# Order of 512- and 256-column products in the gate and up projections of four FFN sublayers

## The chip, the core and the metric

The kernel runs on one core of one Trainium2 chip. The metric is the device time of one execution, in microseconds; the median of the runs counts. A NeuronCore's engines work side by side and tell each other of finished work by semaphores: TensorE (PE in the profile; its weight loads are listed apart, as PEld), VectorE (DVE), ScalarE (ACT), GpSimd (POOL) and SyncE (SP), which issues DMAs here.

## The reference

A decoder trunk of two layers on one sequence of 256 tokens, model width 1024, all in float32. Each layer is FFN, token mixer, FFN (sparse attention, NSA, in layer 0; forgetting attention, FoX, in layer 1), which makes six sublayers, numbered 0 to 5; 0, 2, 3 and 5 are FFNs. Each is wrapped in two RMSNorms and added to the residual. What the change touches is the first half of the FFN:

```python
def swiglu(x, w_gate, w_up, w_down):        # 1024x2816, 1024x2816, 2816x1024
    return (jax.nn.silu(x @ w_gate) * (x @ w_up)) @ w_down
```

## The kernel before

Every float32 operand is split into two parts that TensorE multiplies at its fast float32 rate (type fp32r): a high part (the operand rounded) and a low part (what is left). A product is then high x high + high x low + low x high. Weights arrive by DMA in `raw`, a ring of four units of 1 MB; ScalarE writes the high part `whi` (line 530), VectorE the low part `wlo` (line 782).

An FFN has 2816 hidden columns, worked off in 11 chunks of 256. A chunk has three units: gate columns, up columns and down rows. From chunk 2 on the loop of `ffn` on TensorE (lines 1464 to 1500) does, for each chunk c: gate of c into the PSUM banks OB and OB+1, up of c into GB and GB+1, and the down rows of chunk c-2. Before each of them it waits: gate and up for the sums of the chunk before (`gate_sum`, `up_sum`, which free the banks) and for `w_lo`, the low part of their weights; the down rows for the low part of their hidden columns. Chunks 0 and 1 are done apart, at the opening of the sublayer, and the last three chunks' down rows at its close.

Gate and up are both done by `twin_features` (line 1225). A unit of weights is 1024 x 256: eight row blocks k of 128, times two halves a of 128 columns. The activations lie as `xhl[:, k, 2, 256]`, high part and low part side by side. For each half a, in its own PSUM bank:

- eight high products, one per k: the 128x128 block of `whi` is the stationary operand, and the 512 columns of `xhl` (both parts) are streamed past it. Columns 0 to 255 of the bank take high x high, columns 256 to 511 take high x low;
- then eight low products, one per k: the block of `wlo` is stationary, and only the 256 columns of the activations' high part (`xhi`) are streamed; they add to columns 0 to 255.

```python
for k in range(KT):
    mm(ps[:, bank + a, 0:2 * S], wh[:, k, cols], xhl[:, k, :, :]..., k == 0, False)
for k in range(KT):
    last = mm(ps[:, bank + a, 0:S], wl[:, k, cols], xhi[:, k, :], False, k == KT - 1)
```

So each product has its own weight load, and TensorE's order is eight highs, eight lows, eight highs, eight lows, and then the next unit. `unit_done` is raised once, behind the last low of the unit; ScalarE and VectorE then join the two column groups of the banks (lines 578, 582, 855, 864), and SyncE issues the load of the unit four further on into the ring (line 339).

Other products that the prediction reads: the down rows (`rows`, line 1348; `hhi`, `hlo` are the hidden columns) are 24 products of 512 columns; `tokens` (line 1209) makes products of 256 columns with 128-column weights; `gates` (line 1503) makes products of 256 columns with weights of 32 columns in the FoX sublayer. The attention projections also use `twin_features` (line 1660), as do chunk 1's gate and up in sublayer 0 (lines 1483 and 1487). All matrix products are issued from one line, `mm` at 1182, so the trace is read by the names of the tiles: `ps<-xhl,whi` with 512 columns is a high product, `ps<-xhl,wlo` with 256 a low one.

Of the kernel before, what the change touches and what calls it, by code (L numbers as in the profile page):

```python
# [30 lines left out]
P = 128  # L31
D = 1024
S = 256
KT = D // P
# [21 lines left out]
U0 = [sum(UNITS[k] for k in KINDS[:s]) for s in range(len(KINDS))]  # L56
NUNITS = sum(UNITS[k] for k in KINDS)
NSUB = len(KINDS)
FFN_OF = {0: 0, 2: 1, 3: 2, 5: 3}
WHICH = [(0, 0), None, (0, 1), (1, 0), None, (1, 1)]  # L60
NORM = [(0, 0), (0, 2), (0, 4), (1, 0), (1, 2), (1, 4)]
# [2 lines left out]
PARTED = [0, 1]  # L64
for n in range(1, NSUB):
    PARTED += [U0[n] + 1, U0[n] + 2]
# [52 lines left out]
def trunk(nc, x, norm_g, w_gate, w_up, w_down, rel_bias, nsa_in, cmp_pe, cmp_w1, cmp_b1, cmp_w2,  # L119
          nsa_out, fox_in, fox_bf, fox_out, consts, onehots, out, scratch):  # L120
    with ExitStack() as ctx:
        def sb(name, shape, dt=F32):
            return ctx.enter_context(nc.sbuf_tensor(name, shape, dt))

        def sem(name):
            return ctx.enter_context(nc.semaphore(name))
# [7 lines left out]
        xhl = sb("xhl", [P, KT, 2, S], F32R)  # L134
        xhi, xlo = xhl[:, :, 0, :], xhl[:, :, 1, :]
# [57 lines left out]
        bf = sb("bf", [32, 1])  # L193
        ss = sb("ss", [P, 4 * NSUB])
        ss_half = sb("ss_half", [P, 4 * NSUB])
        ms_half = sb("ms_half", [P, 4 * NSUB])
        ms = sb("ms", [P, 4 * NSUB])
        rstd = sb("rstd", [P, 4 * NSUB])
        half = sb("half", [P, 1])
# [9 lines left out]
        ps = ctx.enter_context(nc.psum_tensor("ps", [P, 8, 512], F32))  # L209
        ident = cst[:, C_ID:C_ID + P]  # L210
        YB, GB, UB, OB, MB = 0, 4, 5, 6, 7
# [6 lines left out]
        w_hi, w_lo, unit_done = sem("w_hi"), sem("w_lo"), sem("unit_done")  # L218
# [54 lines left out]
        def gate_unit(u0, c):  # L273

            return u0 + (0 if c == 0 else 2 if c == 1 else 3 * c - 2)

        def down_unit(u0, c):
            return u0 + 6 + 3 * c - (c > 8) * 2 * (c - 8)
# [242 lines left out]
        def _(act):  # L521
# [85 lines left out]
            def ffn(s):  # L607
                f, u0 = FFN_OF[s], U0[s]

                def columns(c):  # L610
                    gate_cross_out(f, u0, c)
                    hi(gate_unit(u0, c) + 3)
                    silu(f, u0, c)
                    up_cross_out(f, u0, c)
                if s == 0:
                    hi(u0 + 2)
                    silu(f, u0, 0)
                    hi(u0 + 3)
                else:
                    silu(f, u0, 0)  # L620
                hidden_hi(f, u0, 0)
                hi(u0 + 4)
                columns(1)
                if s == 0:
                    act.wait_ge(gw_in, 16 * 3)
                    nc.scalar.activation(ghi[:, :, :], gw, ACT.Copy).then_inc(ghi_ready, 1)
                for c in range(2, NCH - 1):
                    hidden_hi(f, u0, c - 1)
                    hi(down_unit(u0, c - 2))
                    columns(c)  # L630
                    hi(gate_unit(u0, c + 1) + 1)
                hidden_hi(f, u0, NCH - 2)
                hi(u0 + 30)
                columns(NCH - 1)
                hi(u0 + 32)
                hidden_hi(f, u0, NCH - 1)
                hi(u0 + 33)
# [140 lines left out]
        def _(dve):  # L778
# [99 lines left out]
            def ffn(s):  # L878
                f, u0 = FFN_OF[s], U0[s]

                def columns(c):
                    gate_add(f, c)
                    lo(gate_unit(u0, c) + 3)
                    product(f, u0, c)
                if s == 0:
                    lo(u0 + 2)
                    product(f, u0, 0)
                    lo(u0 + 3)
                else:
                    lo(u0 + 3)  # L890
                    product(f, u0, 0)
                hidden_lo(f, 0)
                lo(u0 + 4)
                columns(1)
                if s == 0:
                    dve.wait_ge(ghi_ready, 1)
                    nc.vector.tensor_tensor(glo[:, :, :], gw, ghi[:, :, :].bitcast(F32), ALU.subtract).then_inc(glo_ready, 1)

                    dve.wait_ge(pre_mm, 1)
                    nc.vector.tensor_copy(smallT[:, :], ps[:, YB + 1, 0:36])  # L900
                    nc.vector.tensor_copy(vec[:, :], ps[0:H, YB + 1, 64:64 + SCORES]).then_inc(pre_evac, 1)
                for c in range(2, NCH - 1):
                    hidden_lo(f, c - 1)
                    lo(down_unit(u0, c - 2))
                    columns(c)
                    lo(gate_unit(u0, c + 1) + 1)
                hidden_lo(f, NCH - 2)
                lo(u0 + 30)
                columns(NCH - 1)
                hidden_lo(f, NCH - 1)  # L910
                lo(u0 + 32)
# [268 lines left out]
        def _(pe):  # L1180
            def mm(out_, l, r, start, stop):
                return nc.tensor.matmul(out_, l, r, start=start, stop=stop)  # L1182
# [8 lines left out]
            def wcols(slot):  # L1191
                return [w[:, slot, :].rearrange("p (k n) -> p k n", k=KT) for w in (whi, wlo)]
# [29 lines left out]
                if TT - 1 in tiles:  # L1222
                    last.then_inc(unit_done, 1)

            def twin_features(u, bank, between=None):


                pe.wait_ge(w_lo, u + 1)
                wh, wl = wcols(u % RING)
                for a in range(2):  # L1230
                    if a == 1 and between:
                        between()
                    cols = slice(a * P, (a + 1) * P)
                    for k in range(KT):
                        mm(ps[:, bank + a, 0:2 * S], wh[:, k, cols], xhl[:, k, :, :].rearrange("p b n -> p (b n)"), k == 0, False)
                    for k in range(KT):
                        last = mm(ps[:, bank + a, 0:S], wl[:, k, cols], xhi[:, k, :], False, k == KT - 1)
                last.then_inc(unit_done, 1)

            def twin_high(u, bank, t, before={}):  # L1240
# [211 lines left out]
            def setup():  # L1452

                pe.wait_ge(small_in, 32)
                pe.wait_ge(cst_in, 16)
                nc.tensor.transpose(ps[:, YB + 1, 0:36], small[:, :], cst[0:36, C_ID:C_ID + 36])
                pe.wait_ge(tab_in, 32)
                pe.wait_ge(oh_in, 16)
                mm(ps[0:H, YB + 1, 64:64 + SCORES], tab[:, :], back, True, True).then_inc(pre_mm, 1)

            def next_T(s):
                return (lambda: transpose_input(s + 1, 0)) if s + 1 < NSUB else None

            def ffn(s):
                f, u0 = FFN_OF[s], U0[s]

                def product_T():

                    pe.wait_ge(prod_ready, NCH * f + 1)
                    for a in range(2):  # L1470
                        for t in range(TT):
                            last = nc.tensor.transpose(ps[:, PTB, a * S + t * P:a * S + (t + 1) * P],
                                                       prod_sb[:, t * UC + a * P:t * UC + (a + 1) * P], ident)
                    last.then_inc(prodT_mm, 1)

                def left_of(c):
                    if c == NCH - 1:
                        return lambda k: (xhi[:, k, :], xlo[:, k, :])
                    return lambda k: (hhi[:, c % 2, k, :], hlo[:, c % 2, k, :])

                if s == 0:
                    open_sublayer(s)
                    twin_features(u0 + 2, OB, product_T)
                else:
                    open_sublayer(s, product_T)
                if s == 0:
                    twin_features(u0 + 3, GB)
                    setup()
                for c in range(2, NCH):
                    pe.wait_ge(gate_sum, (NCH - 1) * f + c - 1)  # L1490
                    twin_features(gate_unit(u0, c), OB)
                    pe.wait_ge(up_sum, (NCH - 1) * f + c - 1)
                    twin_features(gate_unit(u0, c) + 1, GB)
                    if c < NCH - 1:
                        if s == 0 and c == 2:
                            pe.wait_ge(pre_evac, 1)
                        pe.wait_ge(hlo_ready, NCH * f + c - 1)
                        u = down_unit(u0, c - 2)
                        rows(u, u % RING, left_of(c - 2), c == 2)
                close_sublayer(u0 + 30, [left_of(c) for c in range(NCH - 3, NCH)],  # L1500
                               lambda i: pe.wait_ge(hlo_ready, NCH * f + NCH - 2 + i), next_T(s), 0)
# [145 lines left out]
            for s, kind in enumerate(KINDS):  # L1647
                u0 = U0[s]
# [34 lines left out]
                if kind == "nsa":  # L1683
# [36 lines left out]
                    for k in range(3, 9):  # L1720
# [4 lines left out]
                        if k == 5:  # L1725
                            pe.wait_ge(gate_ready, 1)
                            for t in range(TT):
                                last = nc.tensor.transpose(ps[:, NGB, S + 48 * t:S + 48 * (t + 1)], gateT[:, t * P:(t + 1) * P], cst[0:48, C_ID:C_ID + 48])
# [40 lines left out]
```

## Time and profile before

| what | value |
|---|---|
| runs | 1025.02, 1025.35, 1028.08 us; median 1025.35 |
| span of the profiled execution, first to last instruction | 1022.4 us |
| that execution's own time, with what lies around the span | not given by the page; median of the runs less this span: 2.95 us |
| TensorE matmul busy / weight loads busy | 1010.1 us (99%) / 866.0 us (85%) |
| VectorE / ScalarE / GpSimd busy | 638.3 (62%) / 518.8 (51%) / 119.1 us (12%) |
| HBM read | 185.99 MB, 183 GB/s over the span |

The span is that of one execution under the profiler, the runs are others. Matmuls are pipelined and their ends are modelled: the matmul that is listed with 0.40 us is followed by the next one long before these are over. A busy share of 99% therefore says that TensorE always has a product under way, not that it couldn't go faster. In a list in order of time the first column is the start of a group of like instructions, and the count stands at the end of the line, so a pace can be read from two starts and the count between them. Starts are printed to 0.01 us.

### The profile page before, as it was taken

How to read it: one execution, taken by the hardware profiler on the slowest of the kernel's cores; microseconds unless marked ns; L12 is line 12 of the kernel's file. 1: busy time of each engine (PE TensorE's matmuls, PEld its weight loads, DVE VectorE, ACT ScalarE, POOL GpSimd, SP SyncE). 2: the span in 40 equal slices, each digit the busy share in tenths (PEclk: the TensorE clock that was granted, in tenths of full speed). 3: DMA queues.
4: the chain of work that ended last, by engine and by line, in shares of the span. 5: the costliest groups of instructions: out<-in, count | busy, mean ns of one | idle time of the engine just before them, and what ended most of it. 6: DMA issues, size and time to landing. Idle time of an engine off the chain costs nothing.

```text
span 1022.4 us, 14363 instructions
## 1 busy us (share of the span) xinstructions
PE 1010.1 (99%) x5979; PEld 866.0 (85%) x5979; DVE 638.3 (62%) x761; ACT 518.8 (51%) x712; POOL 119.1 (12%) x213
## 2 busy tenths in 40 slices
PE   8999999999999999999999999999999999999997
PEld 7888888898667998888889888888988689888886
DVE  5656565747686765655576655556548776555654
ACT  5544445644564554454464444445556665454442
POOL 0000000213263300000030000001103320000000
PEclk9999999999999999999999999999999999999999
DMA  9767775577403275565556565655674336655651
GB/s 260 251 205 251 233 236 197 174 226 235 137 1 124 83 247 176 195 195 179 202 166 224 188 202 175 200 193 178 210 254 166 114 103 210 202 183 188 204 174 74
DMA packets 138424, 189.58 MB, mean 185 GB/s; under 512 B 7442, under 2 KB 120439, under 8 KB 138360
## 3 DMA queue, kind: packets, MB, share of 16 engines
q1 hardware_dynamic: 133734, 172.83, 52.2%
q0 software_dynamic: 4480, 15.77, 4.6%
q8 instruction: 47, 0.77, 0.3%
q14 instruction: 17, 0.14, 0.0%
q10 hardware_dynamic: 146, 0.07, 0.0%
HBM read 185.99 MB, written 1.09 MB: 183 GB/s over the span
## 4 chain that ended last, share of the span: by engine, by line
PE 94%; POOL 2%; DVE 2%; DMA 1%; ACT 1%; issue 1%; DVEq 0%; POOLq 0%; ACTq 0%
PE ps L1182 90%; PE ps L1594 2%; PE ps L1407 1%; POOL ms L417 1%; DMA kvN<-kvN 1%; POOL rstd L419 0%; ACT work L556 0%; POOL ms_half L413 0%; DMA res<-in_x 0%; DVE normed L839 0%; DVE res L823 0%; DVE work L936 0%; DVE probT_buf L955 0%; POOL work L450 0%; ACT work L645 0%
## 5 line engine op out<-in xcount | busy, mean ns | idle before, releaser
L782 DVE TENSOR_TENSOR wlo<-raw,whi 128x2048 fp32r<-128x2048 f32 x145 | 332.6, 2294 | 127.8 <-ACT whi L530 127.7
L1182 PE MATMUL ps<-xhl,whi 128*128 128x512 f32 (+1 forms) x1664 | 387.5, 376 | 0.0
L1182 PEld LDWEIGHTS ps<-xhl,whi 128*128 128x128 f32 x1664 | 287.1, 189 | 49.8 <-issue 2.8
L530 ACT ACTIVATE whi<-raw 128x2048 fp32r<-128x2048 f32 x150 | 286.3, 1909 | 27.8 <-DMA raw<-in_fox_w_in 10.4
L1182 PEld LDWEIGHTS ps<-xhl,wlo 128*128 128x128 f32 x1536 | 207.9, 190 | 13.8
L1182 PE MATMUL ps<-xhl,wlo 128*128 128x256 f32 x1536 | 213.1, 282 | 0.0
L1182 PE MATMUL ps<-whi,xhl 128*128 128x256 f32 (+1 forms) x640 | 131.9, 319 | 0.1
L1182 PE MATMUL ps<-whi,hhi 128*128 128x512 f32 x320 | 124.9, 390 | 0.0
L1182 PE MATMUL ps<-wlo,hhi 128*128 128x512 f32 x320 | 124.9, 390 | 0.0
L1182 PE MATMUL ps<-whi,hlo 128*128 128x512 f32 x320 | 124.5, 389 | 0.0
L1182 PEld LDWEIGHTS ps<-whi,xhl 128*128 128x128 f32 x640 | 100.7, 191 | 9.8 <-issue 2.9
L413 POOL TENSOR_SCALAR ms_half<-ss_half 128x1 f32<-128x1 f32 x22 | 15.8, 720 | 614.0 <-ACT work L556 614.0
L1182 PE MATMUL ps<-wlo,xhl 128*128 128x256 f32 (+1 forms) x320 | 84.2, 316 | 0.0
L605 ACT ACTIVATE hhi<-work 128x512 fp32r<-128x512 f32 x36 | 22.8, 633 | 107.3 <-PE ps L1182 99.0
L578 ACT ACTIVATE work<-ps 128x512 f32<-128x512 f32 x40 | 23.9, 597 | 100.1 <-PE ps L1182 100.0
L582 ACT ACTIVATE work<-ps 128x512 f32<-128x512 f32 x40 | 23.9, 597 | 94.1 <-PE ps L1182 94.1
L1182 PEld LDWEIGHTS ps<-whi,hlo 128*128 128x128 f32 x320 | 60.1, 188 | 12.8
L1182 PEld LDWEIGHTS ps<-whi,hhi 128*128 128x128 f32 x320 | 60.2, 188 | 11.6
L1182 PEld LDWEIGHTS ps<-wlo,hhi 128*128 128x128 f32 x320 | 60.2, 188 | 11.1
L864 DVE TENSOR_TENSOR work<-work,ps 128x512 f32<-128x512 f32 x40 | 27.5, 688 | 51.5 <-ACT work L582 51.4
L1182 PEld LDWEIGHTS ps<-wlo,xhl 128*128 128x128 f32 x320 | 55.4, 191 | 3.5
L855 DVE TENSOR_TENSOR work<-work,ps 128x512 f32<-128x512 f32 x40 | 27.5, 687 | 44.1 <-ACT work L578 44.1
(173 smaller groups left out, 776.4 us busy)
## 6 DMA issues: line engine op xcount, KB each, us to landing
raw<-in_ffn_w_down SPq DMA_DIRECT2D x44, 1024.0 KB, 4.9
raw<-in_ffn_w_gate SPq DMA_DIRECT2D x40, 1024.0 KB, 5.4
raw<-in_ffn_w_up SPq DMA_DIRECT2D x40, 1024.0 KB, 5.4
raw<-in_fox_w_in SPq DMA_DIRECT2D x10, 1024.0 KB, 5.4
raw<-in_nsa_w_in SPq DMA_DIRECT2D x8, 1024.0 KB, 5.5
big<-in_nsa_cmp_w POOLq DMA_DIRECT2D x8, 512.0 KB, 6.5
raw<-in_nsa_w_out SPq DMA_DIRECT2D x4, 1024.0 KB, 5.6
raw<-in_fox_w_out SPq DMA_DIRECT2D x4, 1024.0 KB, 4.9
```

Of the source, the lines that this page charges most:

```text
L413: nc.gpsimd.tensor_scalar(ms_half[:, i:i + 1], ss_half[:, i:i + 1], scale / D, eps, ALU.mult, ALU.add).then_inc(half_mean, 1)
L417: nc.gpsimd.tensor_scalar(ms[:, i:i + 1], ss[:, i:i + 1], scale / D, eps, ALU.mult, ALU.add).then_inc(mean_ready, 1)
L530: nc.scalar.activation(whi[:, u % RING, :], raw_of(u), ACT.Copy).then_inc(w_hi, 1)
L578: nc.scalar.activation(silu_sb.rearrange("p (a n) -> p a n", a=2), cross_of(OB), ACT.Copy).then_inc(gate_cross, 1)
L582: nc.scalar.activation(up_sb.rearrange("p (a n) -> p a n", a=2), cross_of(up_bank(f, c)), ACT.Copy).then_inc(up_cross, 1)
L605: nc.scalar.activation(dst, src.rearrange("p (a n) -> p a n", a=2), ACT.Copy).then_inc(hhi_ready, 1)
L782: nc.vector.tensor_tensor(wlo[:, u % RING, :], raw_of(u), whi[:, u % RING, :].bitcast(F32), ALU.subtract).then_inc(w_lo, 1)
L855: nc.vector.tensor_tensor(v, v, main_of(OB), ALU.add).then_inc(gate_sum, 1)
L864: nc.vector.tensor_tensor(v, v, main_of(up_bank(f, c)), ALU.add).then_inc(up_sum, 1)
L1182: return nc.tensor.matmul(out_, l, r, start=start, stop=stop)
L1407: last = nc.tensor.transpose(ps[:, YB + 2 * t + b, k * P:(k + 1) * P], normed[:, t, (4 * b + k) * P:(4 * b + k + 1) * P], ident)
L1594: last = nc.tensor.transpose(ps[:, GB + a, k * P:(k + 1) * P], prob[b][:, a, k * P:(k + 1) * P], ident)
```

## The change

`twin_features` gets an `order`. With a number, each half's eight highs and eight lows are done in groups: that many highs, then the lows of the same k, then the next group; eight (the default, `KT`) is the order of before. With `"across"`, the eight highs of half 0 come first, then alternately a low of half 0 and a high of half 1, and last the eight lows of half 1. The chunks from 2 on use 1 in sublayer 0, 2 in sublayer 2, 4 in sublayer 3 and "across" in sublayer 5. Which products there are, their operands, banks and semaphores stay.

```diff
+ORDER = {0: 1, 2: 2, 3: 4, 5: "across"}
...
-            def twin_features(u, bank, between=None):
+            def twin_features(u, bank, between=None, order=KT):
 
 
                 pe.wait_ge(w_lo, u + 1)
                 wh, wl = wcols(u % RING)
+
+                def high(a, k):
+                    mm(ps[:, bank + a, 0:2 * S], wh[:, k, a * P:(a + 1) * P], xhl[:, k, :, :].rearrange("p b n -> p (b n)"), k == 0, False)
+
+                def low(a, k):
+                    return mm(ps[:, bank + a, 0:S], wl[:, k, a * P:(a + 1) * P], xhi[:, k, :], False, k == KT - 1)
+
+                if order == "across":
+                    for k in range(KT):
+                        high(0, k)
+                    for k in range(KT):
+                        low(0, k)
+                        high(1, k)
+                    for k in range(KT):
+                        last = low(1, k)
+                    last.then_inc(unit_done, 1)
+                    return
                 for a in range(2):
                     if a == 1 and between:
                         between()
-                    cols = slice(a * P, (a + 1) * P)
-                    for k in range(KT):
-                        mm(ps[:, bank + a, 0:2 * S], wh[:, k, cols], xhl[:, k, :, :].rearrange("p b n -> p (b n)"), k == 0, False)
-                    for k in range(KT):
-                        last = mm(ps[:, bank + a, 0:S], wl[:, k, cols], xhi[:, k, :], False, k == KT - 1)
+                    for k0 in range(0, KT, order):
+                        for k in range(k0, k0 + order):
+                            high(a, k)
+                        for k in range(k0, k0 + order):
+                            last = low(a, k)
                 last.then_inc(unit_done, 1)
...
                 for c in range(2, NCH):
                     pe.wait_ge(gate_sum, (NCH - 1) * f + c - 1)
-                    twin_features(gate_unit(u0, c), OB)
+                    twin_features(gate_unit(u0, c), OB, None, ORDER[s])
                     pe.wait_ge(up_sum, (NCH - 1) * f + c - 1)
-                    twin_features(gate_unit(u0, c) + 1, GB)
+                    twin_features(gate_unit(u0, c) + 1, GB, None, ORDER[s])
```

## Rows read from the trace of the kernel before

**Rows 1.** The page's busy times, and the chain that ended last, by line.
```profile
PE 1010.1 (99%) x5979; PEld 866.0 (85%) x5979; DVE 638.3 (62%) x761; ACT 518.8 (51%) x712; POOL 119.1 (12%) x213
...
PE ps L1182 90%; PE ps L1594 2%; PE ps L1407 1%; POOL ms L417 1%; DMA kvN<-kvN 1%; POOL rstd L419 0%; ACT work L556 0%; POOL ms_half L413 0%; DMA res<-in_x 0%; DVE normed L839 0%; DVE res L823 0%; DVE work L936 0%; DVE probT_buf L955 0%; POOL work L450 0%; ACT work L645 0%
```

**Rows 2.** Waits of TensorE, the longest two: us in total, times, longest.
```profile
PE ps L1182 <- DMA gain_row<-in_norm_g: 2.2, 1, 2.2
PE ps L1594 <- DVE probT_buf L955: 1.3, 3, 0.6
```

**Rows 3.** Busy times by stretch: FFN chunks of sublayers 0 and 5.
```profile
core 0: us, PE busy (x) PEld busy (x) DVE busy (x) ACT busy (x) POOL busy (x), PEclk, DMA share, GB/s
36.00:195.50 159.50, 159.50 (x836) 136.94 (x835) 96.05 (x78) 77.82 (x77) 11.17 (x17) 1.00 0.68 225
...
850.20:1016.00 165.80, 165.80 (x889) 143.53 (x888) 97.04 (x74) 78.53 (x76) 1.01 (x3) 1.00 0.55 180
```

**Rows 4.** Timeline of TensorE in sublayer 0: start us, us, what.
```profile
42.09 2.00 PE L1182 MATMUL ps<-xhl,whi 128*128 128x512 f32 x8
43.93 1.12 PE L1182 MATMUL ps<-xhl,wlo 128*128 128x256 f32 x8
44.88 2.00 PE L1182 MATMUL ps<-xhl,whi 128*128 128x512 f32 x8
...
47.68 0.40 PE L1182 MATMUL ps<-whi,hhi 128*128 128x512 f32 x1
47.91 0.40 PE L1182 MATMUL ps<-wlo,hhi 128*128 128x512 f32 x1
48.15 0.39 PE L1182 MATMUL ps<-whi,hlo 128*128 128x512 f32 x1
48.38 0.40 PE L1182 MATMUL ps<-whi,hhi 128*128 128x512 f32 x1
48.61 0.39 PE L1182 MATMUL ps<-wlo,hhi 128*128 128x512 f32 x1
48.84 0.39 PE L1182 MATMUL ps<-whi,hlo 128*128 128x512 f32 x1
...
52.92 0.39 PE L1182 MATMUL ps<-whi,hlo 128*128 128x512 f32 x1
53.15 1.98 PE L1182 MATMUL ps<-xhl,whi 128*128 128x512 f32 x8
54.96 1.11 PE L1182 MATMUL ps<-xhl,wlo 128*128 128x256 f32 x8
55.91 2.00 PE L1182 MATMUL ps<-xhl,whi 128*128 128x512 f32 x8
```

**Rows 5.** Timeline of TensorE, two short windows inside the lows from 54.96.
```profile
55.07 0.52 PE L1182 MATMUL ps<-xhl,wlo 128*128 128x256 f32 x3
...
55.55 0.52 PE L1182 MATMUL ps<-xhl,wlo 128*128 128x256 f32 x3
```

**Rows 6.** Timeline of TensorE, NSA opening: first of 48 products, and the next run.
```profile
208.71 0.28 PE L1182 MATMUL ps<-whi,xhl 128*128 128x256 f32 x1
...
214.47 2.08 PE L1182 MATMUL ps<-xhl,whi 128*128 128x256 f32 x16
```

**Rows 7.** Timeline of TensorE, FoX gates (32-column weights): 20 products from first to last.
```profile
739.51 0.39 PE L1182 MATMUL ps<-xhl,ghi 128*32 128x256 f32 x2
...
741.78 0.28 PE L1182 MATMUL ps<-xhl,glo 128*32 128x256 f32 x1
```

**Rows 8.** Timeline of VectorE, low parts of weights; TensorE's first uses, sublayer 0.
```profile
55.88 2.29 DVE L782 TENSOR_TENSOR wlo<-raw,whi 128x2048 fp32r<-128x2048 f32 x1 [1.12 <-ACT whi L530]
61.34 2.29 DVE L782 TENSOR_TENSOR wlo<-raw,whi 128x2048 fp32r<-128x2048 f32 x1 [1.12 <-ACT whi L530]
67.33 2.29 DVE L782 TENSOR_TENSOR wlo<-raw,whi 128x2048 fp32r<-128x2048 f32 x1 [0.79 <-ACT whi L530]
...
64.29 0.40 PE L1182 MATMUL ps<-whi,hhi 128*128 128x512 f32 x1
69.76 1.98 PE L1182 MATMUL ps<-xhl,whi 128*128 128x512 f32 x8
```

**Rows 9.** Groups of weight loads: the lows' (busy us, mean ns of one).
```profile
L1182 PEld LDWEIGHTS ps<-xhl,wlo 128*128 128x128 f32 x1536 | 207.9, 190 | 13.8
```

## The prediction

> **What bounds the kernel now.** I read the page's busy times and its chain of waits first [rows 1]. TensorE's matmuls are busy 1010.1 of 1022.4 us, and the chain that ended last lies 90% on line 1182, the one line from which nearly every product is issued. TensorE's own list of waits [rows 2] has no FFN entry: its longest is 2.2 us at the start. Inside the FFN sublayers it waits for nobody. The busy times by stretch [rows 3] say the same: in each of the four stretches (the first and last are shown) the matmul busy time equals the stretch, with the granted clock at 1.00, the 2.4 GHz level. So what counts is how soon one product may start after the one before it, its slot. A busy time or a mean duration doesn't show that, because products overlap; differences of starts do.
>
> The starts [rows 4] give four slots. A high product (512 columns) in a long run of highs takes 18 steps from 48.84 to 52.92, 226.7 ns each. The eight highs from 53.15 to 54.96, which follow highs, keep that pace (1.81 us). Eight highs that follow lows need more: 42.09 to 43.93 is 1.84 us, and in the down rows, which also follow lows, the first five take 1.16 us (47.68 to 48.84) instead of 1.133. So coming from lows to highs loses some 27 ns, spread over five highs: one loses up to 8, two 17 (0.47 us to 48.15), four 23 (0.93 us to 48.61).
>
> A low product (256 columns) takes 0.95 us for eight (54.96 to 55.91). Inside the run [rows 5] four steps from 55.07 to 55.55 take 0.48 us, 120 ns each; the first step, 54.96 to 55.07, takes only 0.11. Other 256-column products in a row with 128-column weights also go at 120: 48 of them from 208.71 to 214.47 [rows 6]. But where the weights have 32 columns [rows 7], 20 steps from 739.51 to 741.78 take 113.5 ns each. The streamed operand is as long there, only the weight load is shorter. So I read 113.5 as the price of streaming 256 columns and 120 as that of loading 128 columns of weights, which is what a run of lows waits for. The first low of a run has its successor's load started on an idle loader, after a whole high, and goes at 0.11: streaming is what is left.
>
> One a-half of a unit, eight highs and eight lows, therefore costs 2.795 us now (42.09 to 47.68 is two of them). A sublayer has 36 such halves (nine chunks, two units, two halves): 100.6 us of its some 165.
>
> **The change, part by part.** It removes and adds nothing: the same 8+8 products per half, the same banks, semaphores, waits and DMAs; only TensorE's order inside a unit differs. Chunks 0 and 1, the projections and the down rows stay. Each unit still signals after its last low, so nobody who waits for it is moved past anything. A sublayer that ends earlier needs its weights earlier, by under 0.3 us per chunk of 16.6. The low parts are there in time: VectorE's three splits of a chunk end at 58.17, 63.63 and 69.62 [rows 8], the first two are used from 64.29 and 69.76 on, the third by the up unit two halves (5.6 us) after that, at 75.3: 5.7 us or more ahead each time. That cover hides the supply at no cost; if it were gone, TensorE would wait for the splits.
>
> Low slots first. Now a run of eight costs 0.1135 + 7 x 0.120 = 0.9535 us. A low directly behind a high goes at 0.1135, another one behind it at 0.120.
> - Sublayer 0 (one by one): 8 x 0.1135 = 0.908, 0.0455 less per half, x36 = -1.64 us.
> - Sublayer 2 (two by two): four at 0.1135, four at 0.120 = 0.934; -0.0195 x36 = -0.70.
> - Sublayer 3 (four by four): two at 0.1135, six at 0.120 = 0.947; -0.0065 x36 = -0.23.
> - Sublayer 5 (across): a unit has eight lows between highs and eight at the end: 0.908 + 0.9535 against 1.907; -0.0455 x18 units = -0.82.
> Together -3.4 us.
>
> High slots: no row shows a high behind a single low, or behind two or four. Lower end: the loss of 27 ns after every run of lows disappears, since a steady alternation settles as the long runs do: -0.027 x36 in each of three sublayers, and in the fourth 0.053 x18: -3.8 us. Upper end: every change from low to high costs again what the first highs of [rows 4] lose. One by one 8 x 8.3 = 67 ns a half against 27, +0.040 x36 = +1.4; two by two 4 x 17, also +1.4; four by four 2 x 23 = 47, +0.7; across 27 + 8 x 8.3 against 53, +0.040 x18 = +0.7: +4.3 us. I take the middle, +0.2: a shorter run of lows should leave a smaller loss, but there are more of them, and the rows give no reason to lean to one end.
>
> Sum: -3.4 + 0.2 = -3.2 us. The profiled execution would go from its span of 1022.4 to 1019.2; the page gives no time around the span, the median of the runs, 1025.35, is 2.95 above it, and that stays. Forecast: 1022.1 us.
>
> Here a rule speaks against the change. The row first: with 128 columns of weights a low in a run takes 120 ns, with 32 columns 113.5 [rows 6, 7]. The Trainium skill, page "TensorE: Matmul & The Clock Gate", section "LDWEIGHTS (loading the stationary operand)", gives a load as columns over 1.2 GHz, an estimate of 107 ns for 128 columns, and its section "Back-to-back issue gap" gives 256/2.4 + 2.5 = 109 ns for a low alone; by these two figures a load hides under a low, order would not matter, and the sum would be 0 instead of -3.2. The trace disagrees by 6.5 ns per low, and the measurement decides.
>
> **The rivals.** (0.3% of the time, 3.1 us, is about what a measurement of this kernel can tell from no change.)
>
> Rival 1, everything settles: highs at 226.7 behind any low. -3.4 - 3.8 = -7.2, 1018.1 us. For it: every long run of one kind in rows 4 to 7 settles to one pace. Against it: the loss after lows is there each time lows end, and the new orders make lows end more often.
>
> Rival 2, the loss repeats in full at each change: -3.4 + 4.3 = +0.9, 1026.3 us, no change that can be told. For it: the first highs behind lows lose it at two different places of rows 4. Against it: no row shows it after so short a run.
>
> Rival 3, the order doesn't matter: each product hides exactly the load of its successor, and the loader sets 120 ns for any low, while the highs stay as they are. The lows then lose their one cheap first slot, under 10 ns per half, and the time is 1025.4 to 1026.2. Against it: the first low of a run [rows 5], which hides such a load in 0.11. This is also where the rule above would lead.
>
> Rival 4, slower: a high's weights have only one low to load under, and that load is late. Then every low takes 120 (+0.0065 x36 in three sublayers, x18 in the last, together +0.8) and every high behind it starts with the full loss (+4.3): +5.1 us, 1030.5. It decides where eight alternating pairs take more than 2.82 us, against 2.795 now (3.1 us over the 144 halves is 0.02 each). For it: weight-load records last 190 ns on average [rows 9], longer than a low. Against it: such records overlap in a run of lows, which goes at 120.
>
> **How the numbers follow.** Chances: forecast 0.40, rival 1 0.28, rival 2 0.19, rival 3 0.05, rival 4 0.08. The forecast's own spread (-1.5 to -5) lies a little more than half beyond 0.3%: 0.22 of its 0.40. Faster: 0.22 + 0.28 = 0.50. Within 0.3%: 0.18 + 0.19 + 0.05 = 0.42. Slower: 0.08. The range reaches from rival 1 with 0.7 us for the spread of runs, 1017.4, to rival 2 with a little, 1026.6. Only rival 4 and the tails are left out.
>
> **What would show it.** In the profile of after, a half of sublayer 0 should take about 2.75 us, one of sublayer 2 and 3 about 2.78, and a unit of sublayer 5 about 5.55; low slots behind a high at 0.11, and TensorE still waiting for nothing in the FFN. A half at 2.72 in sublayer 0 means rival 1, at 2.79 rival 2 or 3, over 2.82 rival 4. The forecast is wrong if low slots behind single highs stay at 0.12, if highs behind single lows are not between 226 and 236 ns, or if TensorE begins to wait for weights.

## The result, and the profile after

The changed kernel takes 1027.22 us (median of 20 runs, 1026.24 to 1030.94) against 1025.34 for the kernel before (20 runs beside it). The ratio is 1.0022, 95% interval 1.0013 to 1.0030: 1.3 to 3.1 us more. Forecast were 1022.1 us, range 1017.4 to 1026.6. The profiled execution's span went from 1022.4 to 1025.8 us.

The page's busy times and its chain by line, of the changed kernel (line numbers are one or more higher than before), answer to [rows 1]:

```profile
PE 1012.1 (99%) x5979; PEld 863.7 (84%) x5979; DVE 638.2 (62%) x761; ACT 518.7 (51%) x712; POOL 118.8 (12%) x213
...
PE ps L1183 90%; PE ps L1612 2%; PE ps L1425 1%; DMA kvN<-kvN 1%; POOL ms L418 1%; POOL rstd L420 1%; DVE normed L840 1%; ACT work L557 0%; POOL ms_half L414 0%; DVE res L824 0%; DMA res<-in_x 0%; DVE work L937 0%; DVE probT_buf L956 0%; ACT work L563 0%; POOL work L451 0%
```

Waits of TensorE in the changed kernel, the longest three and the one for weights, which answer to [rows 2]:

```profile
PE ps L1183 <- DMA gain_row<-in_norm_g: 2.3, 1, 2.3
PE ps L1183 <- DMA kvN<-kvN: 2.1, 1, 2.1
PE ps L1612 <- DVE probT_buf L956: 1.3, 3, 0.6
...
PE ps L1183 <- DVE wlo L791: 0.5, 1, 0.5
```

Busy times by stretch in sublayers 0 and 5, answering to [rows 3] (columns as there):

```profile
36.00:195.50 159.50, 159.50 (x830) 135.66 (x831) 94.55 (x75) 76.88 (x76) 11.14 (x17) 1.00 0.69 225
...
853.00:1019.00 166.00, 166.00 (x888) 143.06 (x887) 97.04 (x74) 78.10 (x75) 1.01 (x3) 1.00 0.56 180
```

TensorE's one wait for weights is 0.5 us at the opening of sublayer 0, before the first changed product. Inside these stretches it is busy throughout, as before, its clock is granted in full, and the first stretch's 159.5 us hold 830 matmuls in place of 836. So the time inside the chunks went into the slots. Not all of the 3.4 us between the two spans is theirs: the wait for `kvN`, in the attention of sublayer 1, was shorter in the profile of before.

```profile
PE ps L1182 <- DMA kvN<-kvN: 0.9, 1, 0.9
```

It lasts 0.9 to 2.9 us in the profiles of the full kernels, whatever their order. What the change does is therefore read from the chunks. The timeline of TensorE in sublayer 0 (order 1; first column: start in us):

```profile
55.20 0.40 PE L1183 MATMUL ps<-xhl,whi 128*128 128x512 f32 x1
55.44 0.28 PE L1183 MATMUL ps<-xhl,wlo 128*128 128x256 f32 x1
55.55 0.40 PE L1183 MATMUL ps<-xhl,whi 128*128 128x512 f32 x1
55.79 0.28 PE L1183 MATMUL ps<-xhl,wlo 128*128 128x256 f32 x1
55.91 0.40 PE L1183 MATMUL ps<-xhl,whi 128*128 128x512 f32 x1
56.15 0.28 PE L1183 MATMUL ps<-xhl,wlo 128*128 128x256 f32 x1
56.26 0.40 PE L1183 MATMUL ps<-xhl,whi 128*128 128x512 f32 x1
56.50 0.28 PE L1183 MATMUL ps<-xhl,wlo 128*128 128x256 f32 x1
...
57.32 0.40 PE L1183 MATMUL ps<-xhl,whi 128*128 128x512 f32 x1
```

Highs take 0.24 us here, lows 0.11 or 0.12. From 55.20 to 57.32 are six pairs, 353 ns each; eight highs and eight lows of [rows 4] took 2.795 us, 349 a pair. In sublayer 2 (order 2) four pairs from 387.01 to 388.40 take 1.39 us, 348 each:

```profile
387.01 0.40 PE L1183 MATMUL ps<-xhl,wlo 128*128 128x256 f32 x2
...
388.40 0.40 PE L1183 MATMUL ps<-xhl,wlo 128*128 128x256 f32 x2
```

How long a chunk takes is read from the down rows' first products, eight chunks apart. The first and the last such start in sublayers 0 and 2:

```profile
47.24 0.40 PE L1183 MATMUL ps<-whi,hhi 128*128 128x512 f32 x1
181.59 0.40 PE L1183 MATMUL ps<-whi,hhi 128*128 128x512 f32 x1
381.09 0.40 PE L1183 MATMUL ps<-whi,hhi 128*128 128x512 f32 x1
513.80 0.40 PE L1183 MATMUL ps<-whi,hhi 128*128 128x512 f32 x1
```

134.35 / 8 = 16.79 us and 132.71 / 8 = 16.59 us. In the same way, and with all starts between, the mean slots of each kind of product over these eight chunks (from each product's start to the next one's):

| | highs, ns | lows, ns | down rows, ns | chunk, us |
|---|---|---|---|---|
| before, each sublayer | 229.2 | 119.1 | 227.8 | 16.613 |
| after, 0 (order 1) | 236.0 | 116.8 | 229.3 | 16.793 |
| after, 2 (order 2) | 232.8 | 115.2 | 227.2 | 16.589 |
| after, 3 (order 4) | 231.6 | 118.4 | 228.5 | 16.684 |
| after, 5 (across) | 232.5 | 117.9 | 227.8 | 16.680 |

Nine chunks each: +1.62 - 0.22 + 0.64 + 0.60 = +2.6 us, in the measured interval. Split by kind (288 highs, 288 lows, 216 down products a sublayer): the lows gained 2.3 us (0.66 + 1.12 + 0.20 + 0.35), the highs lost 4.6 (1.96 + 1.04 + 0.69 + 0.95), the down rows lost 0.3. In sublayer 0 the slots repeat every three pairs: the highs take 233, 241 and 236 ns, the lows behind them 117, 120 and 113. The question is what the highs lose their time to.

### The profile page after: what moved, and what is told of

Read it like the earlier page. It is cut to its first block, busy times and chain, and to the rows that moved or that the text cites. A ratio compares the mean times of both kernels' runs of the same rounds, so it can differ in the third digit from the quotient of the medians.

```text
span 1025.8 us, 14363 instructions
## 1 busy us (share of the span) xinstructions
PE 1012.1 (99%) x5979; PEld 863.7 (84%) x5979; DVE 638.2 (62%) x761; ACT 518.7 (51%) x712; POOL 118.8 (12%) x213
## 4 chain that ended last, share of the span: by engine, by line
PE 93%; DVE 2%; POOL 2%; DMA 1%; ACT 1%; issue 1%; DVEq 0%; POOLq 0%; ACTq 0%
PE ps L1183 90%; PE ps L1612 2%; PE ps L1425 1%; DMA kvN<-kvN 1%; POOL ms L418 1%; POOL rstd L420 1%; DVE normed L840 1%; ACT work L557 0%; POOL ms_half L414 0%; DVE res L824 0%; DMA res<-in_x 0%; DVE work L937 0%; DVE probT_buf L956 0%; ACT work L563 0%; POOL work L451 0%
## 5 line engine op out<-in xcount | busy, mean ns | idle before, releaser
L1183 PE MATMUL ps<-xhl,whi 128*128 128x512 f32 (+1 forms) x1664 | 457.5, 379 | 0.0
L1183 PEld LDWEIGHTS ps<-xhl,whi 128*128 128x128 f32 x1664 | 279.8, 189 | 43.8 <-issue 2.8
L1183 PE MATMUL ps<-xhl,wlo 128*128 128x256 f32 x1536 | 296.2, 281 | 0.0
L1183 PEld LDWEIGHTS ps<-xhl,wlo 128*128 128x128 f32 x1536 | 250.3, 189 | 23.3
```

## The experiments

### Is it the pattern alone: one order everywhere

```diff
-ORDER = {0: 1, 2: 2, 3: 4, 5: "across"}
+ORDER = {0: 2, 2: 2, 3: 2, 5: 2}
```

That is order 2 everywhere. A second kernel has `{0: 1, 2: 1, 3: 1, 5: 1}`, order 1 everywhere.

> Order 2 in all four FFN sublayers. In the changed kernel the chunk of sublayer 2 (order 2) takes 16.59 us against 16.61 before. If a pattern's cost belongs to the pattern alone, every chunk of all four sublayers takes 16.59, and the total falls by 36 x 0.02 = 0.8 us against before, which a timing can hardly tell. If it depends on the sublayer (its neighbours, its data), the chunks of sublayers 0, 3 and 5 differ from 16.59.

Measured: chunks of 16.587 to 16.589 us in all four sublayers; ratio to before 0.9994 (0.9983 to 1.0005), which the runs can't tell from no change.

> Order 1 in all four FFN sublayers. In the changed kernel the chunk of sublayer 0 (order 1) takes 16.79 us against 16.61. If the cost belongs to the pattern: 36 chunks x 0.18 = +6.5 us against before, a ratio of 1.0063, clearly slower. If only sublayer 0 is so: about the time of the changed kernel, +2 us.

Measured: 16.79 us in all sublayers, ratio 1.0053 (1.0040 to 1.0065), 1030.61 us. The cost belongs to the pattern, not to the sublayer (whose weights and data differ), and the timing (5.9 us more by the medians) bears out what the traces say of the chunks (6.3).

### Fewer changes: sixteen highs, then sixteen lows

```diff
-    for k in range(KT):
-        high(0, k)
-    for k in range(KT):
-        low(0, k)
-        high(1, k)
-    for k in range(KT):
-        last = low(1, k)
+    for a in range(2):
+        for k in range(KT):
+            high(a, k)
+    for a in range(2):
+        for k in range(KT):
+            last = low(a, k)
```

This order, under the name "across", was used in all four sublayers.

> In all four sublayers a unit does the sixteen highs of both halves first and then the sixteen lows. One change from lows to highs per unit in place of two. If each such change costs the 27 ns that the rows of before show and the cheap first low of a run is worth 6.5 ns: -21 ns per unit, x 72 units = -1.5 us, chunks at 16.57. If what is lost depends on the number of lows and not on the number of changes: no difference to before, 16.61.

Measured: chunks of 16.573 us, as worked out; ratio 0.9985 (0.9974 to 0.9995), 1023.11 us. The timeline of this kernel, first and last start of the down rows eight chunks apart in sublayer 0:

```profile
47.41 0.40 PE L1183 MATMUL ps<-whi,hhi 128*128 128x512 f32 x1
179.99 0.40 PE L1183 MATMUL ps<-whi,hhi 128*128 128x512 f32 x1
```

132.58 / 8 = 16.57 us. The mean high slot is 227.5 ns, the mean low 119.5. Half as many changes from lows to highs cost half as much behind long runs of lows. For short runs that count isn't enough. Taken over the settled 226.7 ns, the highs and down rows of a chunk lose together:

| order | changes from lows to highs in a chunk | lost by highs and down rows, us | for each change, ns |
|---|---|---|---|
| sixteens | 2 | 0.055 | 27 |
| eights (before) | 4 | 0.110 | 27 |
| 4 | 8 | 0.202 | 25 |
| 2 | 16 | 0.208 | 13 |
| across | 18 | 0.214 | 12 |
| 1 | 32 | 0.361 | 11 |

More changes lose more, but a change behind one or two lows loses less than half. And the lows gain: most of all in order 2, whose chunk (16.59 us) is therefore shorter than that of 4 (16.68) and even that of eights (16.61), which change less often.

### Which of the two costs: the load or the streamed length

```diff
-ORDER = {0: 1, 2: 2, 3: 4, 5: "across"}
+ORDER = {0: (1, 32, 32, 512, 256), 2: (8, 32, 32, 512, 256), 3: (1, 128, 32, 512, 256), 5: (1, 32, 128, 512, 256)}
...
+                wide, narrow, hn, ln = order[1:] ...
...
+                    m, n = (wide, hn) if k else (P, 2 * S)
+                    mm(ps[0:m, bank + a, 0:n], wh[:, k, a * P:a * P + m], xhl[:, k, :, :]...[:, 0:n], k == 0, False)
...
+                    m, n = (narrow, ln) if k < KT - 1 else (P, S)
+                    return mm(ps[0:m, bank + a, 0:n], wl[:, k, a * P:a * P + m], xhl[:, k, :, :]...[:, 0:n], False, k == KT - 1)
```

The five numbers are the order, the weight columns of highs and of lows, and the streamed columns of highs and of lows. A narrower load makes a narrower product too (`ps[0:m]`): these kernels don't part the two, and where the text says "load" it may be the product. Kernels that leave work out were profiled once each. Their numbers are differences of starts in that one execution; in the stretches that are read the granted clock was 1.00, and from the second chunk of a sublayer on, chunks agree within 1 ns.

> Leaves work out: in gate and up from chunk 2 on only the first high and the last low of a half have 128 weight columns. Sublayer 0: order 1, all others with 32 weight columns; sublayer 2: order 8, 32 columns; sublayer 3: order 1, highs with 128 and lows with 32; sublayer 5: order 1, highs with 32 and lows with 128. Theory A, the weight load costs (each product waits for, or is slowed by, the load of its successor): with 32 columns a pair settles at 227 + 113 = 340 ns in sublayer 0 against 353 in the changed kernel, and the loss behind lows vanishes in sublayer 2; of sublayers 3 and 5 the one whose load under the low is narrow (5) settles at 340, the other stays near 353. Theory B, the change of the streamed length from 256 to 512 costs, whatever the weights: 353 per pair in sublayers 0, 3 and 5, and in sublayer 2 the first five highs still take 1.16 us.

Measured, chunks of sublayers 0, 2, 3, 5: 16.513, 16.580, 16.675, 16.607 us. Neither theory: narrow loads alone don't bring the 340 ns per pair (it is 345 on average in sublayer 0). The telling place is in sublayer 5 (highs narrow, lows 128 wide). The timeline of TensorE, where the first half of gate ends; the high at 874.23 is the first of the second half, whose weights have 128 columns and are loaded under the low before it:

```profile
873.21 0.39 PE L1183 MATMUL ps<-xhl,whi 128*32 128x512 f32 x1
873.43 0.28 PE L1183 MATMUL ps<-xhl,wlo 128*128 128x256 f32 x1
873.55 0.39 PE L1183 MATMUL ps<-xhl,whi 128*32 128x512 f32 x1
873.77 0.28 PE L1183 MATMUL ps<-xhl,wlo 128*128 128x256 f32 x1
873.89 0.39 PE L1183 MATMUL ps<-xhl,whi 128*32 128x512 f32 x1
...
874.23 0.40 PE L1183 MATMUL ps<-xhl,whi 128*128 128x512 f32 x1
...
874.58 0.39 PE L1183 MATMUL ps<-xhl,whi 128*32 128x512 f32 x1
...
874.93 0.40 PE L1183 MATMUL ps<-xhl,whi 128*32 128x512 f32 x1
...
875.28 0.40 PE L1183 MATMUL ps<-xhl,whi 128*32 128x512 f32 x1
```

Until 874.23 a pair takes 340 ns (873.21 to 873.89 are two): no loss at all, although the streamed length changes with every product. That tells against theory B. From 874.23 on pairs take 350 (874.23 to 875.28 are three), and the pace doesn't come back, although all later loads under lows are narrow again. So a third theory was formed: one load too long for the low that covers it puts TensorE out of a settled pace, and it stays out.

### Streamed lengths under the same alternation

```diff
-ORDER = {0: 1, 2: 2, 3: 4, 5: "across"}
+ORDER = {0: (1, 128, 128, 512, 384, -1), 2: (1, 128, 128, 384, 384, -1), 3: (1, 128, 128, 512, 320, -1), 5: (1, 64, 64, 512, 256, -1)}
...
+                    m, n = (narrow, ln) if k < KT - 1 else (P, 2 * S if step != order else S)
+                    return mm(ps[0:m, bank + a, 0:n], wl[:, k, a * P:a * P + m], xhl[:, k, :, :]...[:, 0:n], False, k == KT - 1)
```

The highs are cut in the same way. (`step` is the order, the first of the numbers; since `order` holds all six, the last low of a half streams 512 columns. The sixth number is for the next kernel.)

> Computes other sums: order 1 in all four FFN sublayers from chunk 2 on, but the last low of a half streams 512 columns, and sublayer 0 streams 384 in the other lows, sublayer 2 384 in highs and lows, sublayer 3 320 in the lows; sublayer 5 has 64 weight columns in place of 128 (but for the first high and the last low of a half). Theory C, a 128-column load that doesn't fit under a 113 ns low knocks TensorE out of its settled pace: here every load fits, so all settle at columns/512 x 226.7 ns: pairs of 397, 340, 368 and 340 ns, no slot of 512 columns over 228. Theory B, a change of the streamed length costs some 13 ns per pair: 410, 340, 381 and 353. Theory A with a load of 120 ns as a mere lower bound of each slot gives the same as C and no lasting loss anywhere.

Measured, pairs inside a half (differences of starts): lows of 384 columns 413 to 414 ns (238 + 176; 407 in the first half of gate), all of 384 columns 347 (173.5 each), lows of 320 columns 376 to 380 (at most 235 + 145), 64 weight columns 340 (226.7 + 113), the last after two or three pairs. The pace is lost under lows of 384 and 320 columns too, which stream for 170 and 142 ns by the pace of 226.7 for 512, longer than the 120 ns that the prediction read as the price of a 128-column load. So the word "fit" in theory C is wrong. Theory B's sums for the first three come out within 7 ns, but its 353 for the last one doesn't: with half-wide loads the alternation of 512 and 256 costs nothing.

### One wide load

```diff
-ORDER = {0: 1, 2: 2, 3: 4, 5: "across"}
+ORDER = {0: (1, 32, 128, 512, 256, -1), 2: (1, 32, 128, 512, 256, 2), 3: (8, 32, 32, 512, 256, -1), 5: (2, 32, 32, 512, 256, -1)}
...
+                    m, n = (wide, hn) if k and not (k == kick and a == 0 and bank == OB) else (P, 2 * S)
```

The sixth number, `kick`, is the place of one wide high in each chunk. The lows are as in the kernel before this one.

> Leaves work out: from chunk 2 on all highs have 32 weight columns but the first of a half, so that loads under lows are narrow; in sublayers 0 and 2 the lows keep 128; the last low of a half streams 512 columns. Sublayer 0: order 1; sublayer 2: the same, but one high per chunk (k = 2 in the first half of gate) has 128 weight columns; sublayer 3: order 8, lows with 32; sublayer 5: order 2, lows with 32. Theory C: sublayers 0, 3 and 5 keep the settled pace all the time (226.7 and 113.3, also for highs behind eight lows), chunks in sublayer 2 are longer than in 0 by far more than the one late load (7 ns): the pace stays lost for the 29 pairs that follow, at 3 to 13 ns each, 0.1 to 0.35 us per chunk. Theory A (each slot waits for its own load alone): sublayer 2 is longer by 7 to 15 ns per chunk. Theory B: highs behind lows lose 7 ns or more in all of them.

Measured: 16.773 us per chunk in sublayer 0 and 17.107 in sublayer 2. The timeline of sublayer 0, at the change from down rows to gate:

```profile
69.68 0.39 PE L1183 MATMUL ps<-xhl,whi 128*128 128x512 f32 x1
69.90 0.28 PE L1183 MATMUL ps<-xhl,wlo 128*128 128x256 f32 x1
70.02 0.39 PE L1183 MATMUL ps<-xhl,whi 128*32 128x512 f32 x1
...
70.36 0.39 PE L1183 MATMUL ps<-xhl,whi 128*32 128x512 f32 x1
...
71.72 0.39 PE L1183 MATMUL ps<-xhl,whi 128*32 128x512 f32 x1
```

Six pairs from 69.68 to 71.72, 340 ns each; it stays so through the chunk, over the change of the bank too. The same place in sublayer 2, where the third high has 128 columns:

```profile
402.54 0.39 PE L1183 MATMUL ps<-xhl,whi 128*128 128x512 f32 x1
...
402.88 0.39 PE L1183 MATMUL ps<-xhl,whi 128*32 128x512 f32 x1
...
403.22 0.40 PE L1183 MATMUL ps<-xhl,whi 128*128 128x512 f32 x1
...
403.57 0.39 PE L1183 MATMUL ps<-xhl,whi 128*32 128x512 f32 x1
...
403.92 0.40 PE L1183 MATMUL ps<-xhl,whi 128*32 128x512 f32 x1
```

Two pairs at 340 ns, then 350 each (403.22 to 403.92 are two), and 11 ns over the settled pair on average until the unit's end and beyond, to the down rows, whose first two products bring the pace back. The wide high itself starts on time, at 403.22, so its load didn't hold it up; the loss begins only with its own slot. One load that was 96 columns wider costs 0.334 us in each chunk, some 11 ns in each of the 30 pairs that follow. That refutes theory A (7 to 15 ns) and, with the settled sublayer 0, theory B. Sublayers 3 and 5, forecast at the settled pace (16.773 us), were not: 17.027 and 16.978 us. Eight narrow highs in a row take 226 to 235 ns and don't settle (mean high slot 231.5, against 229.2 for the wide ones of before). So it isn't the width alone either.

### What else loses the pace

```diff
-ORDER = {0: 1, 2: 2, 3: 4, 5: "across"}
+ORDER = {0: (1, 32, 128, 32, 32), 2: (1, 32, 128, 64, 128), 3: (1, 32, 128, 96, 128), 5: (1, 32, 32, 32, 32)}
...
+                    m = (kh if k == 2 and a == 0 and bank == OB else wide) if k else P
...
+                    m = (kl if k == 2 and a == 0 and bank == OB else narrow) if k < KT - 1 else P
```

The last two numbers are the weight columns of the high (`kh`) and of the low (`kl`) at k = 2 of gate's first half.

> Leaves work out. Base: the settled alternation (order 1, highs 32 weight columns, lows 128, the last low of a half 512 streamed columns), 16.773 us per chunk; with one 128-column load under a low it took 17.107. Now once per chunk, at k = 2 of gate's first half: in sublayer 0 a low with 32 weight columns (a narrow load under a high), in sublayer 2 a high with 64 (a half-wide load under a low), in sublayer 3 a high with 96; in sublayer 5 all lows but the last of a half have 32, no wide load under a low anywhere. Theory C (the trigger is a load too long for the low that covers it): sublayers 0 and 2 stay at 16.773, sublayer 3 does if 96 columns still fit, sublayer 5 at 16.773 too. Theory D (any change of the load's length under a product of the same kind disturbs the pace): 0, 2 and 3 all rise by 0.1 to 0.33 us, and 5 settles again after each half's first pairs.

Measured, chunks of sublayers 0, 2, 3, 5: 17.100, 16.775, 16.847, 16.896 us. The first two starts of the down rows, in sublayers 0 and 2:

```profile
48.00 0.40 PE L1183 MATMUL ps<-whi,hhi 128*128 128x512 f32 x1
65.10 0.40 PE L1183 MATMUL ps<-whi,hhi 128*128 128x512 f32 x1
386.27 0.40 PE L1183 MATMUL ps<-whi,hhi 128*128 128x512 f32 x1
403.05 0.39 PE L1183 MATMUL ps<-whi,hhi 128*128 128x512 f32 x1
```

One narrow load under a high loses the pace as fully (+0.327) as one wide load under a low (+0.334). One half-wide load under a low loses nothing (+0.001). One of 96 columns loses it, and it comes back with the next half (+0.073). With narrow loads everywhere pairs alternate between 340 and 347 ns. Theory C fails in sublayers 0 and 5, theory D in sublayer 2.

### One change per chunk

```diff
-    twin_features(gate_unit(u0, c), OB, None, ORDER[s])
-    pe.wait_ge(up_sum, (NCH - 1) * f + c - 1)
-    twin_features(gate_unit(u0, c) + 1, GB, None, ORDER[s])
+    for u, bank in ((gate_unit(u0, c), OB), (gate_unit(u0, c) + 1, GB)):
+        if bank == GB:
+            pe.wait_ge(up_sum, (NCH - 1) * f + c - 1)
+        pe.wait_ge(w_lo, u + 1)
+        wh = wcols(u % RING)[0]
+        for a in range(2):
+            for k in range(KT):
+                mm(ps[:, bank + a, 0:2 * S], wh[:, k, a * P:(a + 1) * P], xhl..., k == 0, False)
+    twin_low(gate_unit(u0, c), OB)
+    twin_low(gate_unit(u0, c) + 1, GB)
```

> Full computation. In each chunk from 2 on: the 16 highs of gate, the 16 highs of up, the 16 lows of gate, the 16 lows of up, then the down rows: one change from lows to highs per chunk, where the version with sixteens has two. Theory C: each change costs 27 ns less the cheap first low (6.5): 16.573 - 0.021 = 16.553 us per chunk, 36 x 0.06 = 2.1 us less than before. If the later end of gate delays its ring slot's next load too much, TensorE waits for weights and the chunk is longer than 16.57.

Measured: chunks of 16.553 us, as worked out, but the whole is slower, 1034.64 us, ratio 1.0085 (1.0068 to 1.0103). In this kernel the longest wait of TensorE is one that the other versions do not have, for the low parts of whole units (line 783); no other full version waits over 0.5 us for low parts:

```profile
PE ps L1183 <- DVE wlo L783: 5.0, 8, 1.0
```

At the close of sublayer 0 its timeline shows two of them and one for the hidden columns (idle time before, and what ended it, in brackets):

```profile
183.39 0.47 PE L1183 MATMUL ps<-whi,hhi 128*128 128x512 f32 x1 [0.24 <-DVE wlo L783]
187.35 1.20 PE L1183 MATMUL ps<-whi,xhl 128*128 128x512 f32 x4 [0.98 <-DVE xhl L877]
189.55 1.06 PE L1183 MATMUL ps<-wlo,xhl 128*128 128x512 f32 x2 [1.00 <-DVE wlo L783]
```

All eight such waits stand at the closes of the four sublayers, two in each. The last chunk's gate ends after its up's highs. So its hidden columns, and the down weights that take its place in the ring, arrive late where no further chunk covers it: VectorE starts the last low part of the down weights at 187.21 us, in the next kernel at 183.74. After these waits the clock was granted at 0.50, the 1.2 GHz level, from 189.76 to 193.17 us, which costs some 1.7 us more in this execution. The next kernel keeps the thirty-twos for chunks 2 to 8 and does 9 and 10 in sixteens.

> Full computation. Chunks 2 to 8 as in the version with thirty-twos (16 + 16 highs, then 32 lows), chunks 9 and 10 as in the one with sixteens, so that the close of the sublayer gets its weights and hidden columns as early as before. If the slower end of the version with thirty-twos comes from the last chunk's later gate alone: chunks of 16.553 us in the middle, no wait of TensorE for weights, some 2 us less than before (1022.4 against 1024.5). If TensorE waits for weights at other places as well: more than 1024.

Measured: 1022.34 us, ratio to before 0.9977 (0.9964 to 0.9990), TensorE waits for no weights, chunks of 16.553 and two of 16.573. Its down rows in sublayer 0, first and last start eight chunks apart:

```profile
47.51 0.40 PE L1183 MATMUL ps<-whi,hhi 128*128 128x512 f32 x1
179.98 0.40 PE L1183 MATMUL ps<-whi,hhi 128*128 128x512 f32 x1
```

So what the thirty-twos lost, they lost at the closes. Chunks 9 and 10 were changed together, and the run doesn't tell which of them counts. It beats both kernels, the one before and the changed one. That it also beats the one with sixteens (0.9985) is borne out by the chunks, not by the timings, whose intervals overlap.

## Why the prediction was wrong

**The bound was right.** TensorE is the limit, no wait came inside the chunks, the weights' cover held, and the slots decide.

**The lows: sign right, two thirds of the size.** Forecast -3.4 us, measured -2.3 (0.7 in place of 1.64 in sublayer 0, 0.35 in place of 0.82 in 5, but 1.1 in place of 0.70 in 2). The step "a low directly behind a high goes at 0.1135" was taken from the first low of a run, which stands behind eight highs at their settled pace. Behind a single high only one low in three is so quick; in sublayer 0 they take 0.11 or 0.12 us, 116.8 ns on average.

**The highs: this step failed.** Between -3.8 and +4.3 the prediction took the middle, +0.2, because "the rows give no reason to lean to one end". Measured were +4.6, and +0.3 more in the down rows: past the upper end. (The lower end's own sum is -3.9; that changes nothing.) No row of before showed the loss behind a short run of lows; the table of changes does. It comes back at each change from lows to highs, 25 ns behind four lows, 13 behind two, 11 behind one. The upper end had priced these at 23, 17 and 8. So the upper end was right within a few ns a change, and the middle was the mistake: some 4 of the 4.7 us by which this term was missed. By sublayer the upper end said +1.4, +1.4, +0.7 and +0.7; highs and down rows together took +2.3, +0.9, +0.8 and +0.9.

The rest is what single lows do. The upper end let one high behind a single low lose what the first high behind eight lows loses, 8 ns. But TensorE doesn't begin each pair anew: out of its settled pace it loses 6, 14 and 9 ns in the highs in turn and some in two lows of three, and an alternation of 512 and 256 columns with full weight loads never lets it back. Order 1 loses 353 - 340 = 13 ns in each pair, order 8 before only 349 - 340 = 9. The 27 ns of [rows 4] are the price of getting the pace back behind eight lows, in five long products. That number isn't fixed: in the down rows it takes two behind order 2, nine behind order 4 and ten behind order 1.

**The signs.** A half took 2.82 us in sublayer 0 (2.75 was forecast) and 2.80 in 3 (2.78), a unit 5.61 in 5 (5.55). The 2.78 of sublayer 2 was met, by luck: its lows gained more than forecast and its highs lost more. The sign for the highs, between 226 and 236 ns, sits on its edge (236.0 on average); that single lows stay at 0.12 is true of one in three, at 120 ns, and nearly of another, at 117.

**The rivals.** Rival 1 (everything settles) is refuted by the 353 ns. Rival 2 (the loss repeats, 1026.3) names the right mechanism and is 0.9 us short of the median: its lows gain too much, and its highs lose too little in order 1 and across. Rival 3 is refuted: the order matters. Rival 4's price per half, over 2.82 us, is met in sublayer 0 alone, 8 x (236.0 + 116.8) = 2.822, and not for its reason: lows don't take 120 throughout, the high behind one wide load started on time, and a wide load isn't needed to lose the pace. The result lies between rivals 2 and 4, 0.22% above before, within the 0.3% that had a chance of 0.42.

**Hidden loads.** The Trainium skill, "TensorE: Matmul & The Clock Gate", section "Step-by-step: what each phase is for", says that loading the next weights takes no read bandwidth from the running product. No run here measures bandwidth. Of time the runs say something else: one load of another width, once per chunk, that doesn't hold up its own product is followed by 60 slots that are longer by 0.334 us in all.

**What stays open.** What the settled pace is inside TensorE, and so why a change of width or length loses it. It held with loads of 128 columns under 512 streamed ones, with 32 or 64 under 256 between such highs, and with 64 under both; it was lost with 128 under 256, 320 or 384, with 96 under 256, and with 32 under 512. Whether it is the load that counts, or the product with these weights, no run tells: both were narrowed together. The bank is not the cause. In the across order the neighbours write different banks, and its eight alternating pairs repeat order 1's slots (lows 113, 117, 120; highs 233, 241, 236). The last of them, in the changed kernel:

```profile
885.22 0.40 PE L1183 MATMUL ps<-xhl,whi 128*128 128x512 f32 x1
885.45 0.28 PE L1183 MATMUL ps<-xhl,wlo 128*128 128x256 f32 x1
885.57 0.40 PE L1183 MATMUL ps<-xhl,whi 128*128 128x512 f32 x1
885.81 1.12 PE L1183 MATMUL ps<-xhl,wlo 128*128 128x256 f32 x8
```

Nor are the data (the four sublayers of before have the same slots) or the clock, granted in full in all these stretches.

## What to carry to other kernels

When products of different lengths share TensorE, group them in long runs: each change from a long run of short products to long ones costs (27 ns here), and alternating them one by one costs more in sum (13 ns a pair), though each weight load still seems hidden. Short groups have to be measured: two by two was as good here as eight by eight, four by four was worse than both. A pace read inside a run doesn't hold for a mixture; price a new order only from a row with the same neighbours, and if there is none, suspect the upper end. Grouping further pays until a later end of one unit reaches a place where nothing covers it.

## What was not expected of the hardware

One narrow weight load (32 columns in place of 128) under a 512-column product slowed the pairs that followed as much as one wide load under a 256-column product: 0.327 and 0.334 us per chunk of 16.77. Eight highs in a row, behind eight lows, don't settle with 32 weight columns (231.5 ns on average), while with 128 they reach 226.7 from the sixth on. And 384-column products in a row settle at 173.5 ns, where the pace of 512 and of 256 columns with narrow weights gives 170.
